# Expert biases loaded and split ahead of the first gather, two weight units asked for at the end of w_o, six idle products in one place

## The chip, the cores and the metric

The kernel runs on one core of a Trainium2 chip. Times are device microseconds (us) from the start of an execution to its end; three timed executions are given by their median. A second, profiled execution leaves the trace that is read here.

## What is computed

One layer of a decoder trunk on 512 tokens and 16 meta tokens with 1024 columns: a mixer (a convolution branch and a gated recurrence, put together and multiplied by `w_o`), then a mixture of experts, then a norm. The change lies at the border of the two, and in the expert part only the biases and the first loads are touched:

```python
h = h + mixer_block(...)                       # ends with (mixed branches) @ w_o
u = rmsnorm(h, g_ffn)
logits = u @ w_router + b_router               # 32 experts
top_val, top_idx = lax.top_k(logits, 4)
gates = softmax(top_val)
# every expert e, on the rows that chose it:
gu = x[rows of e] @ w_gu[e] + b_gu[e]
hdn = (clip(up) + 1) * (gate * sigmoid(1.702 * gate))
y[rows of e] += gate_of_row * (hdn @ w_dn[e] + b_dn[e])
```

## The kernel before

Everything is float32, and each large product is made of three float32r products: a weight tile is split into a high part (a copy to float32r on ScalarE, `weights_hi`) and a low part (the difference, on VectorE, `weights_lo`), and TensorE adds high by high, high by low and low by high (lines 906 to 908).

**The expert part** goes over 32 experts in a loop. An expert's weights come in units of 1 MB: eight for gate and up, four for down. Twelve raw buffers (`raw_weights0` to `11`, slots of a ring) take the loads that SyncE (SP) asks for, and four buffers hold high parts. So a unit passes SP's load, ScalarE's `split_hi`, VectorE's `split_lo` and the 12 matmuls of TensorE in that order; `unit_used` counts the units that TensorE is done with and frees a high buffer four units later and a raw buffer twelve later. Rows of an expert (up to 96) are fetched from memory by an indirect DMA of GpSimd (the gather) into `expert_rows`, turned by eight transposes (`turn_x`, line 563), copied out as `expert_rows_t_hi` (ScalarE, line 1268) and `expert_rows_t_lo` (VectorE, line 1833), and then `gate_up` can start.

**Ahead of the loop** lies the routing. After the products with `w_o` (lines 805 to 807, the semaphore `wo_done` counts them) the last tile of rows is normed, stored by GpSimd to memory (`u_rows`, line 491), multiplied by the router's weights (line 824), and VectorE picks the four experts (lines 1730 to 1738, `member` is `members_ready`). TensorE counts ranks (lines 841 and 846), VectorE makes one-hot slots of them (1742), TensorE makes the table of rows by expert (852), VectorE turns that into indices (1803 to 1809, `table_ready`), and GpSimd sends the first gather. GpSimd then signals `first_gather_sent`, for which VectorE waits ahead of its first weight split.

**Products without a reader.** `keep_busy(n)` issues n float32 products of 128x512 into banks that nobody reads; the trace shows each as two matmul records (line 880). There are two such products between the table of the first three tiles and the last ranks, one after the last ranks, and five after the table.

**The biases** of all experts (32 rows of 3072) are loaded twice, to partitions 0 to 31 and 32 to 63 of `bias_raw`; ScalarE makes the high part of all 64 (line 1306) and VectorE the low part of the second 32 (line 1794) in `bias_hi_lo`. They enter a gate-and-up product by one matmul for each bank, in the last of the eight units (line 921). `bias_raw` lies where raw buffers 10 and 11 lie, so SP waits for `bias_lo` ahead of the load of unit 10.

**SP's order** before: units 0 to 3 of expert 0 (their buffers are free early), a wait for the first gather, four bias loads, units 4 to 9, the wait for `bias_lo`, units 10 and on.

Of the kernel before, what the change touches and what calls it, by code (L numbers as in the profile page):

```python
# [19 lines left out]
F32 = mybir.dt.float32  # L20
# [52 lines left out]
def hybrid_block(nc, x, meta_tokens, lb_logits, g_mix, w_in, w_dw, b_dw, ln_g, ln_b, w_conv_out,  # L73
# [3 lines left out]
    with ctx:  # L77
# [4 lines left out]
        def at(name, shape, dt, offset):  # L82
            return nc.alloc_sbuf_tensor_at(name, [P, *shape], dt, offset=offset)
# [144 lines left out]
        b_raw = at("bias_raw", [3 * D], F32, C0 + 32768)  # L228
# [27 lines left out]
        def sem(name):  # L256
            if name not in sems:
                sems[name] = ctx.enter_context(nc.semaphore(name))
            return sems[name]
# [52 lines left out]
        def _(sp):  # L312
# [81 lines left out]
            sp.wait_ge(sem("gathered"), 16)  # L394
# [3 lines left out]
            for u in range(SPL, GU_U):  # L398
                load_unit(u, u, gu_src(0, u))
            for u in range(2):  # L400
                load_unit(GU_U + u, GU_U + u, gu_src(1, u))
            sp.wait_ge(sem("bias_lo"), 1)
# [155 lines left out]
        def _(pe):  # L558
# [318 lines left out]
            def keep_busy(count):  # L877

                for n in range(count):
                    mm(ps[:, 2 + n % 2, :], lhsT=ones[:], rhs=h_sb[:, n % NT, 0:512], start=True, stop=True)  # L880
# [4 lines left out]
            keep_busy(2)  # L885
            last_ranks([NT - 1])
            keep_busy(1)
# [58 lines left out]
            def experts(r):  # L946
# [3 lines left out]
                if isinstance(r, int):  # L950
                    keep_busy(5)
# [45 lines left out]
        def _(act):  # L997
# [289 lines left out]
            def experts_act(r):  # L1287
# [12 lines left out]
                for q in range(SPL if isinstance(r, int) else 2, GU_U + SPL - 1):  # L1300
                    peeled(q)
                    if isinstance(r, int) and q == SPL:
                        slots_wide(r)
                    if isinstance(r, int) and q == SPL + 1:
                        act.wait_ge(sem("bias_landed"), 64)
                        A(b_hl[0:64, :], b_raw[0:64, :], ACT.Copy).then_inc(sem("bias_hi"), 1)
# [41 lines left out]
            for u in range(2, SPL):  # L1348
                split_hi(16, u, u, first=True)
# [17 lines left out]
        def _(dve):  # L1367
# [456 lines left out]
            def split_lo(n, s):  # L1824

                dve.wait_ge(sem("hi_done"), n + 1)
                TT(w_lo[s % RAW][:], raw[s % RAW][:], w_hi[:, s % SPL, :].bitcast(F32),  # L1827
                   ALU.subtract).then_inc(sem("lo_done"), 1)
# [35 lines left out]
            def experts_dve(r):  # L1864
# [10 lines left out]
                for q in range(2):  # L1875
                    split_lo(unit + q, q)
                xt_lo_out(base)
                for q in range(2, SPL):
                    split_lo(unit + q, q)
# [6 lines left out]
                if isinstance(r, int):  # L1886
                    bias_low()
# [92 lines left out]
```

## Time and profile before

| | us |
|---|---|
| median of three timed executions | 1837.47 (1836.41 to 1838.27) |
| profiled execution | 1834.72 |
| its span, first to last instruction | 1833.0 |
| TensorE busy | 1790.6 (98% of the span) |
| VectorE busy | 1574.7 (86%) |
| ScalarE busy | 1154.9 (63%) |
| GpSimd busy | 188.1 (10%) |
| moved by DMA | 485.07 MB, 265 GB/s on the mean |

TensorE is busy nearly all of the time, so a change counts where TensorE waits or does what nobody reads. The mixer ends at about 641 us of the span, the routing runs from there to the first gather at 654.53 us, and the expert loop ends at about 1806 us. All rows below are from the stretch between 640 and 800 us but for those that show the loop as a whole and the end.

### The profile page before, as it was taken

The numbers are of one execution on the slowest core, as the hardware profiler recorded it, in microseconds if no ns is written. First come the engines' busy times: TensorE is split into PE (matmuls) and PEld (weight loads), VectorE is DVE, ScalarE is ACT, GpSimd is POOL, SyncE is SP. The second block draws the span as 40 slices with busy tenths as digits, with TensorE's granted clock in tenths as the row PEclk, the third lists the DMA queues.
The fourth block names the chain that finished last, engine by engine and source line by source line (L and its number), as shares of the span: only waits on it lengthen the run. The fifth ranks groups of instructions, "written<-read, shape, count | busy, mean of one in ns | idle before, by whom it ended". The sixth has DMA issues, their size and how long they took to land.

```text
span 1833.0 us, 26637 instructions
## 1 busy us (share of the span) xinstructions
PE 1790.6 (98%) x9208; PEld 1371.3 (75%) x9208; DVE 1574.7 (86%) x1492; ACT 1154.9 (63%) x893; POOL 188.1 (10%) x168
## 2 busy tenths in 40 slices
PE   6999999999999989999999999999999999999996
PEld 6899999998778857677777777777777777777773
DVE  5898889988966378999989989998998999999994
ACT  5434555446453166777777777777777777777773
POOL 2000000000000010311211111121121111112000
PEclk9999999999999989999999999999999999999996
DMA  4222222222145169999999999999999999999963
GB/s 134 82 71 79 69 80 70 78 69 70 46 146 188 68 230 366 399 393 400 402 394 385 382 379 380 369 374 383 362 377 377 374 371 375 383 360 382 373 254 110
DMA packets 170386, 485.07 MB, mean 265 GB/s; under 512 B 12215, under 2 KB 94135, under 8 KB 137518
## 3 DMA queue, kind: packets, MB, share of 16 engines
q1 hardware_dynamic: 162606, 461.52, 66.5%
q0 software_dynamic: 7744, 23.08, 5.7%
q8 instruction: 22, 0.36, 0.1%
q14 instruction: 14, 0.11, 0.0%
HBM read 469.88 MB, written 18.87 MB: 267 GB/s over the span
## 4 chain that ended last, share of the span: by engine, by line
PE 87%; DVE 7%; DMA 3%; ACT 1%; issue 1%; SPq 0%; ACTq 0%; DVEq 0%; POOLq 0%
PE ps L906 18%; PE ps L907 18%; PE ps L908 18%; PE ps L602 17%; PE ps L563 3%; PE ps L740 2%; PE ps L630 2%; PE ps L921 2%; DMA raw_weights<-in_w_down_dram 1%; DVE mixer_weights_lo L1421 1%; DVE conv_out_fm L1523 1%; DVE conv_odd_taps L1523 1%; PE ps L805 1%; PE ps L807 1%; PE ps L806 1%
## 5 line engine op out<-in xcount | busy, mean ns | idle before, releaser
L1827 DVE TENSOR_TENSOR weights_lo<-raw_weights,weights_hi 128x2048 fp32r<-128x2048 f32 x384 | 870.3, 2287 | 96.7 <-ACT weights_hi L1241 94.8
L1241 ACT ACTIVATE weights_hi<-raw_weights 128x2048 fp32r<-128x2048 f32 x384 | 732.8, 1917 | 246.2 <-PE ps L908 222.4
L906 PE MATMUL ps<-weights_hi,expert_rows_t_hi 128*96 128x512 f32 x1024 | 404.3, 395 | 4.2 <-issue 2.2
L907 PE MATMUL ps<-weights_lo,expert_rows_t_hi 128*96 128x512 f32 x1024 | 402.2, 393 | 0.0
L908 PE MATMUL ps<-weights_hi,expert_rows_t_lo 128*96 128x512 f32 x1024 | 401.8, 392 | 0.0
L906 PEld LDWEIGHTS ps<-weights_hi,expert_rows_t_hi 128*96 128x96 f32 x1024 | 165.7, 162 | 73.6 <-issue 3.5
L908 PEld LDWEIGHTS ps<-weights_hi,expert_rows_t_lo 128*96 128x96 f32 x1024 | 165.7, 162 | 70.9
L907 PEld LDWEIGHTS ps<-weights_lo,expert_rows_t_hi 128*96 128x96 f32 x1024 | 165.9, 162 | 68.3
L602 PE MATMUL ps<-u_hi,mixer_weights_hi 128*128 128x264 f32 (+1 forms) x752 | 206.8, 329 | 2.4 <-DVE q_fm L1454 1.6
L906 PE MATMUL ps<-weights_hi,hidden_t_hi 128*96 128x512 f32 x512 | 203.1, 397 | 2.3 <-DVE hidden_t_lo L1833 2.3
L602 PE MATMUL ps<-u_lo,mixer_weights_hi 128*128 128x264 f32 (+1 forms) x752 | 201.9, 322 | 0.0
L602 PE MATMUL ps<-u_hi,mixer_weights_lo 128*128 128x264 f32 (+1 forms) x752 | 201.6, 322 | 0.0
L908 PE MATMUL ps<-weights_hi,hidden_t_lo 128*96 128x512 f32 x512 | 201.1, 393 | 0.0
L907 PE MATMUL ps<-weights_lo,hidden_t_hi 128*96 128x512 f32 x512 | 201.1, 393 | 0.0
L1105 ACT ACTIVATE mixer_weights_hi<-mixer_weights 128x1024 fp32r<-128x1024 f32 x64 | 67.7, 1057 | 160.5 <-DMA mixer_weights<-in_w_in_dram 149.5
L1421 DVE TENSOR_TENSOR mixer_weights_lo<-mixer_weights,mixer_weights_hi 128x1024 fp32r<-128x1024 f32 x79 | 95.8, 1221 | 49.9 <-ACT mixer_weights_hi L1105 40.5
L602 PEld LDWEIGHTS ps<-u_hi,mixer_weights_hi 128*128 128x128 f32 x752 | 125.2, 188 | 14.7 <-DVE q_fm L1454 1.8
L602 PEld LDWEIGHTS ps<-u_lo,mixer_weights_hi 128*128 128x128 f32 x752 | 124.9, 188 | 11.5 <-issue 1.4
L602 PEld LDWEIGHTS ps<-u_hi,mixer_weights_lo 128*128 128x128 f32 x752 | 124.9, 188 | 10.9
L906 PEld LDWEIGHTS ps<-weights_hi,hidden_t_hi 128*96 128x96 f32 x512 | 82.9, 162 | 36.0 <-DVE hidden_t_lo L1833 2.5
L908 PEld LDWEIGHTS ps<-weights_hi,hidden_t_lo 128*96 128x96 f32 x512 | 82.9, 162 | 35.5
L907 PEld LDWEIGHTS ps<-weights_lo,hidden_t_hi 128*96 128x96 f32 x512 | 83.0, 162 | 33.3
(295 smaller groups left out, 2103.7 us busy)
## 6 DMA issues: line engine op xcount, KB each, us to landing
raw_weights<-in_w_gate_up_dram SPq DMA_DIRECT2D x256, 1024.0 KB, 8.1
raw_weights<-in_w_down_dram SPq DMA_DIRECT2D x128, 1024.0 KB, 8.3
mixer_weights<-in_w_in_dram SPq DMA_DIRECT2D x64, 512.0 KB, 4.1
mixer_weights<-in_w_conv_out_dram SPq DMA_DIRECT2D x8, 512.0 KB, 4.6
w_o_half<-in_w_o_dram SPq DMA_DIRECT2D x2, 2048.0 KB, 10.4
mixer_weights<-in_w_rnn_out_dram SPq DMA_DIRECT2D x7, 512.0 KB, 5.4
x_sb<-in_x_dram SPq DMA_DIRECT2D x4, 512.0 KB, 5.4
h_tm<-in_x_dram SPq DMA_DIRECT2D x1, 2048.0 KB, 16.5
```

Source lines behind the costliest of these rows:

```text
L563: return pe.transpose(out, in_, ident[0:n, 0:n])
L602: last = mm(bank, lhsT=w[s % MW][:, k, :], rhs=t[:, k, tok], start=k == 0 and w is wm_hi and t is u_hi, stop=k == KD - 1 and w is wm_lo)
L630: last = mm(SC[bank][0:rows, (n % 2) * 256 + c * 64:(n % 2) * 256 + (c + 1) * 64].rearrange("p (b m) -> p b m", m=LEVELS[n]), lhsT=keys, r ...
L740: last = mm(ps[:, j % 4, :], lhsT=w[:, k, :], rhs=t[:, k * SEQ:(k + 1) * SEQ], start=k == 0 and w is w_high and t is hi, stop=k == KD - 1 ...
L906: mm(out, lhsT=hi[:, k, 0:SLOTS], rhs=w_hi[:, s % SPL, w], start=start, stop=False)
L907: mm(out, lhsT=hi[:, k, 0:SLOTS], rhs=w_lo[s % RAW][:, w], start=False, stop=False)
L908: return mm(out, lhsT=lo[:, k, 0:SLOTS], rhs=w_hi[:, s % SPL, w], start=False, stop=stop)
L921: last = mm(ps[0:SLOTS, j, :], lhsT=sel_g[:, 0:SLOTS], rhs=b_hl[:, j * 512:(j + 1) * 512], start=False, stop=True)
L1105: A(wm_hi[s % MW][:], wm[s % MW][:], ACT.Copy).then_inc(sem("mixer_hi"), 1)
L1241: A(w_hi[:, s % SPL, :], raw[s % RAW][:], ACT.Copy).then_inc(sem("hi_done"), 1)
L1421: TT(wm_lo[s % MW][:], wm[s % MW][:], wm_hi[s % MW][:].bitcast(F32), ALU.subtract).then_inc(sem("mixer_lo"), 1)
L1827: TT(w_lo[s % RAW][:], raw[s % RAW][:], w_hi[:, s % SPL, :].bitcast(F32), ALU.subtract).then_inc(sem("lo_done"), 1)
```

## The change

The biases get a home of their own: `bias_raw` moves to the place of three expert tiles that are not written until the first gate-and-up product is done. SP asks for them right behind units 0 to 3, waits for `wo_done`, asks for units 4 and 5, waits for the gather, and asks for units 6 to 11 with no wait for `bias_lo`. ScalarE makes the biases' high part ahead of its split of unit 2, and splits unit 3 behind the copy of the turned rows rather than ahead of it. VectorE makes the biases' low part between the splits of units 0 and 1, ahead of `expert_rows_t_lo`, and splits unit 1 behind that. The two readerless products ahead of the last ranks and the one behind them go; the five behind the table become six.

```diff
-        b_raw = at("bias_raw", [3 * D], F32, C0 + 32768)
+        b_raw = at("bias_raw", [3 * D], F32, W0 + 20480)
...
             for u in range(SPL):
                 load_unit(u, u, gu_src(0, u))
 
-            sp.wait_ge(sem("gathered"), 16)
             for c in range(2):
                 sp.dma_start(b_raw[E * c:E * c + E, 0:2 * D], b_gate_up[0]).then_inc(sem("bias_landed"), 16)
                 sp.dma_start(b_raw[E * c:E * c + E, 2 * D:3 * D], b_down[0]).then_inc(sem("bias_landed"), 16)
-            for u in range(SPL, GU_U):
+            sp.wait_ge(sem("wo_done"), 2 * NT)
+            for u in range(SPL, SPL + 2):
+                load_unit(u, u, gu_src(0, u))
+            sp.wait_ge(sem("gathered"), 16)
+            for u in range(SPL + 2, GU_U):
                 load_unit(u, u, gu_src(0, u))
             for u in range(2):
                 load_unit(GU_U + u, GU_U + u, gu_src(1, u))
-            sp.wait_ge(sem("bias_lo"), 1)
...
-            keep_busy(2)
             last_ranks([NT - 1])
-            keep_busy(1)
...
                 if isinstance(r, int):
-                    keep_busy(5)
+                    keep_busy(6)
...
-                for q in range(SPL if isinstance(r, int) else 2, GU_U + SPL - 1):
+                for q in range(SPL - 1 if isinstance(r, int) else 2, GU_U + SPL - 1):
                     peeled(q)
                     if isinstance(r, int) and q == SPL:
                         slots_wide(r)
-                    if isinstance(r, int) and q == SPL + 1:
-                        act.wait_ge(sem("bias_landed"), 64)
-                        A(b_hl[0:64, :], b_raw[0:64, :], ACT.Copy).then_inc(sem("bias_hi"), 1)
...
-            for u in range(2, SPL):
-                split_hi(16, u, u, first=True)
+            act.wait_ge(sem("bias_landed"), 64)
+            A(b_hl[0:64, :], b_raw[0:64, :], ACT.Copy).then_inc(sem("bias_hi"), 1)
+            split_hi(16, 2, 2, first=True)
             act.wait_ge(sem("u2_kept"), 1)
...
-                for q in range(2):
-                    split_lo(unit + q, q)
+                split_lo(unit, 0)
+                if isinstance(r, int):
+                    bias_low()
                 xt_lo_out(base)
-                for q in range(2, SPL):
+                for q in range(1, SPL):
                     split_lo(unit + q, q)
...
                 for q in range(SPL, SPL + 2):
                     split_lo(unit + q, q)
-                if isinstance(r, int):
-                    bias_low()
                 select(sel_g, 0, "selg_ready")
```

In the two lists of each pair below the line numbers differ by a few, since lines are added and taken away above them. On TensorE, from the table of the third tile to the turn of the first gathered rows, before (`member` by `strictly_before` are the last ranks, `slot_one_hot` by `rows_by_expert` the table, `h_tm` by `ones` the products without a reader):

```order
L880 MATMUL ps<-h_tm,ones 128x512 x2
L841 MATMUL ps<-member,strictly_before 128x32 [waits h_ready,members_ready]
L846 MATMUL ps<-member,ones 128x32
L880 MATMUL ps<-h_tm,ones 128x512
L852 MATMUL ps<-rows_by_expert,slot_one_hot 96x32 [waits slots_ready]
L852 MATMUL ps<-rows_by_expert,slot_one_hot 96x32 x3
L880 MATMUL ps<-h_tm,ones 128x512 x5
L563 MATMUL ps<-ident,expert_rows 128x96 [waits gathered,table_ready]
```

and now:

```order
L843 MATMUL ps<-member,strictly_before 128x32 [waits h_ready,members_ready]
L848 MATMUL ps<-member,ones 128x32
L854 MATMUL ps<-rows_by_expert,slot_one_hot 96x32 [waits slots_ready]
L854 MATMUL ps<-rows_by_expert,slot_one_hot 96x32 x3
L882 MATMUL ps<-h_tm,ones 128x512 x6
L565 MATMUL ps<-ident,expert_rows 128x96 [waits gathered,table_ready]
```

Three products are gone from ahead of the table, and one more stands behind it. On VectorE, from the routing's last step to the first gate values, before:

```order
L1827 TENSOR_TENSOR weights_lo_178<-raw_weights_166,weights_hi 128x2048 [waits hi_done,first_gather_sent]
L1827 TENSOR_TENSOR weights_lo_179<-raw_weights_167,weights_hi 128x2048 [waits hi_done]
L1833 TENSOR_TENSOR expert_rows_t_lo<-ps,expert_rows_t_hi 128x8x96 [waits xhi_ready,x_turned]
L1827 TENSOR_TENSOR weights_lo_180<-raw_weights_168,weights_hi 128x2048 [waits hi_done]
L1827 TENSOR_TENSOR weights_lo_181<-raw_weights_169,weights_hi 128x2048 [waits hi_done]
```

and now (`bias_hi_lo` stood before behind the split of unit 5):

```order
L1825 TENSOR_TENSOR weights_lo_178<-raw_weights_166,weights_hi 128x2048 [waits hi_done,first_gather_sent]
L1792 TENSOR_TENSOR bias_hi_lo<-bias_raw,bias_hi_lo 32x3072 [waits bias_hi]
L1831 TENSOR_TENSOR expert_rows_t_lo<-ps,expert_rows_t_hi 128x8x96 [waits xhi_ready,x_turned]
L1825 TENSOR_TENSOR weights_lo_179<-raw_weights_167,weights_hi 128x2048 [waits hi_done]
L1825 TENSOR_TENSOR weights_lo_180<-raw_weights_168,weights_hi 128x2048 [waits hi_done]
L1825 TENSOR_TENSOR weights_lo_181<-raw_weights_169,weights_hi 128x2048 [waits hi_done]
```

The biases' low part takes the place of unit 1's split ahead of the turned rows. On SP, from the biases to unit 10, now (`raw_weights_166` is buffer 0, so 170 is buffer 4 and 176 is buffer 10):

```order
L395 DMA bias_raw<-in_b_gate_up_dram 32x2048
L396 DMA bias_raw<-in_b_down_dram 32x1024
L395 DMA bias_raw<-in_b_gate_up_dram 32x2048
L396 DMA bias_raw<-in_b_down_dram 32x1024
L360 DMA raw_weights_170<-in_w_gate_up_dram 128x2048 [waits wo_done]
L360 DMA raw_weights_171<-in_w_gate_up_dram 128x2048
L360 DMA raw_weights_172<-in_w_gate_up_dram 128x2048 [waits gathered]
L360 DMA raw_weights_173<-in_w_gate_up_dram 128x2048
L360 DMA raw_weights_174<-in_w_gate_up_dram 128x2048
L360 DMA raw_weights_175<-in_w_gate_up_dram 128x2048
L360 DMA raw_weights_176<-in_w_gate_up_dram 128x2048
```

Before, the first of these rows waited for `gathered` and the last for `bias_lo`.

## Rows read from the trace of the kernel before

**Rows 1.** The page's chain that ended last: shares of the span by engine.

```profile
PE 87%; DVE 7%; DMA 3%; ACT 1%; issue 1%; SPq 0%; ACTq 0%; DVEq 0%; POOLq 0%
```

**Rows 2.** Stretches: start:end, length, each engine's busy us (instructions), PEclk, DMA share, GB/s.

```profile
750.00:800.00 50.00, 49.64 (x232) 34.98 (x231) 47.66 (x28) 37.43 (x24) 14.14 (x6) 1.00 1.02 395
800.00:1700.00 900.00, 900.00 (x4175) 639.88 (x4174) 823.82 (x458) 665.39 (x408) 141.21 (x102) 1.00 1.01 380
```

**Rows 3.** Waits of SP's queue, 700 to 1800 us: total us, times, longest.

```profile
SPq L300 <- PE ps L908: 688.4, 316, 3.0
```

**Rows 4.** The chain in order of time, 650 to 690 us: start, us, what.

```profile
654.53 4.10 DMA expert_rows<-u_rows,gather_rows
...
660.88 11.40 DMA raw_weights<-in_w_gate_up_dram
...
674.13 2.77 ACT bias_hi_lo L1306
676.92 3.35 DVE bias_hi_lo L1794
...
684.86 0.23 PE ps L908
```

**Rows 5.** TensorE's instructions in order of time: start, us, what, [idle before, what ended it].

```profile
647.16 3.65 PE L880 MATMUL ps<-h_tm,ones 128*128 128x512 f32 x4
650.61 0.36 PE L841 MATMUL ps<-member,strictly_before 128*128 128x32 f32 x2
...
652.46 4.54 PE L880 MATMUL ps<-h_tm,ones 128*128 128x512 f32 x10
658.77 0.85 PE L563 MATMUL ps<-ident,expert_rows 96*128 96x96 f32 x8 [1.77 <-DMA expert_rows<-u_rows,gather_rows]
661.80 0.71 PE L906 MATMUL ps<-weights_hi,expert_rows_t_hi 128*96 128x512 f32 x1 [2.18 <-issue]
...
682.76 0.48 PE L906 MATMUL ps<-weights_hi,expert_rows_t_hi 128*96 128x512 f32 x1 [1.42 <-DVE weights_lo L1827]
...
689.07 0.39 PE L921 MATMUL ps<-bias_hi_lo,select_gate_up 128*96 128x512 f32 x1
```

**Rows 6.** VectorE's instructions in order of time, the routing's end and the first splits.

```profile
648.17 0.37 DVE L1736 TENSOR_REDUCE member<-one_hot 128x32 f32<-128x128 f32 x1
...
651.00 0.29 DVE L1749 TENSOR_TENSOR rank_in_chosen<-one_hot,ps 128x128 f32<-128x128 f32 x1 [2.17 <-PE ps L841]
...
653.30 0.18 DVE L1809 TENSOR_SCALAR gather_rows<-scatter_rows 96x32 int32<-96x32 int32 x1
...
655.63 4.49 DVE L1827 TENSOR_TENSOR weights_lo<-raw_weights,weights_hi 128x2048 fp32r<-128x2048 f32 x2 [1.60 <-POOLq L535]
660.63 0.96 DVE L1833 TENSOR_TENSOR expert_rows_t_lo<-ps,expert_rows_t_hi 128x768 fp32r<-128x768 f32 x1 [0.50 <-ACT expert_rows_t_hi L1268]
```

**Rows 7.** GpSimd's last store of normed rows and its first gather.

```profile
646.70 0.53 POOL L491 DMA_DIRECT2D u_rows<-u_tm  x1 [4.43 <-DVE u_tm L1718]
...
654.53 1.03 POOL L503 DMA_INDIRECT expert_rows<-u_rows,gather_rows  x1 [7.30 <-issue]
```

**Rows 8.** ScalarE's instructions in order of time: splits around the turned rows.

```profile
650.50 5.49 ACT L1241 ACTIVATE weights_hi<-raw_weights 128x2048 fp32r<-128x2048 f32 x3
659.72 0.81 ACT L1268 ACTIVATE expert_rows_t_hi<-ps 128x768 fp32r<-128x768 f32 x1 [3.72 <-PE ps L563]
668.93 1.92 ACT L1241 ACTIVATE weights_hi<-raw_weights 128x2048 fp32r<-128x2048 f32 x1 [8.40 <-DMA raw_weights<-in_w_gate_up_dram]
```

**Rows 9.** The page's DMA issues: count, KB each, median us from issue to landing.

```profile
raw_weights<-in_w_gate_up_dram SPq DMA_DIRECT2D x256, 1024.0 KB, 8.1
...
u_rows<-u_tm POOLq DMA_DIRECT2D x4, 512.0 KB, 3.6
```

**Rows 10.** Stretches as in rows 2, around the border and at the end.

```profile
647.30:650.70 3.40, 3.40 (x7) 1.34 (x6) 1.39 (x8) 1.91 (x5) 0.00 (x0) 0.50 0.39 154
657.60:660.90 3.30, 0.85 (x8) 0.70 (x8) 2.80 (x3) 0.81 (x1) 2.07 (x3) 1.00 0.41 117
661.00:667.70 6.70, 5.90 (x14) 3.98 (x15) 6.11 (x7) 0.00 (x0) 0.48 (x1) 0.50 0.99 295
670.00:676.70 6.70, 6.70 (x31) 4.71 (x30) 4.58 (x2) 6.62 (x4) 0.00 (x0) 1.00 1.01 413
...
1811.60:1825.60 14.00, 14.00 (x16) 5.10 (x16) 6.38 (x7) 4.33 (x9) 0.00 (x0) 0.50 0.54 197
```

## The prediction

> **What bounds the kernel now.** I read the page's chain first: TensorE holds 87% of it, DMA 3% and VectorE 7% [rows 1]. Then the stretches of the expert loop: from 800 to 1700 us TensorE is busy in all of the 900 us, at the full clock [rows 2]. The DMA engines are busy there too (share 1.01), so the next question is who waits for whom, and the list of SP's waits answers it: the loads wait for TensorE to free a buffer, 688.4 us in 316 waits [rows 3]. The loop is thus paced by TensorE, and a start of the loop that is earlier by some time ends it earlier by the same. What is left to win lies ahead of the loop's pace, between 647 and 690 us, and there the chain in order of time names what TensorE waits for: the gather of 4.10 us, a weight load, the biases' high part of 2.77 us and their low part of 3.35 us [rows 4], and behind these the split that TensorE waits for at 682.76 us [rows 5].
>
> The sum is made for the profiled execution, 1834.72 us with a span of 1833.0 us; the median of the timed ones is 2.75 us more. I take the change in us from the trace and apply it to the median.
>
> **The first gate-and-up product ends at 689.46 us before** (689.07 and 0.39, [rows 5]). It is 100 matmuls: 8 units of 12, and 4 for the biases. At the full clock one follows the other in 0.23 us [rows 4], so 23.0 us. From its start at 661.80 us it would end at 684.8; the rest is time at half clock at its begin (14 matmuls in 6.70 us, of which 5.9 busy, where a later stretch of that length has 31, [rows 10]), about 2.8 us, and the wait ahead of unit 6, 1.42 us idle and some 0.2 us of a pipeline that starts anew.
>
> **Step 1, the last ranks.** `member` is there at 648.54 us (648.17 and 0.37, [rows 6]), but the ranks start at 650.61 us, since two products without a reader fill 647.16 to 650.6 us [rows 5]; VectorE waits 2.17 us for them [rows 6]. With the two gone the ranks start at about 648.6 us, 2.0 us earlier. They, and the table's last four matmuls, then fall into the stretch of half clock from 647.3 to 650.7 us [rows 10], which I charge 0.2 us; nothing or 0.4 us are the ends. The third product taken away stood in a time in which TensorE waited for VectorE anyway: nothing. So indices at 651.7 us instead of 653.48 us, the gather sent at 652.7 us instead of 654.53 us [rows 6, 7], and landed 4.10 us later, at 656.8 us [rows 4].
>
> **Step 2, six products behind the table.** They start at 650.65 us instead of 652.46 us, and here I expect most of step 1 to be lost. Before, the clock stood at half when the two products ran, and was full again after them; four records took 3.65 us, and the ten that came later 4.54 us, 0.45 us each [rows 5, 10]. Now TensorE idles from 647.2 to 648.6 us and again to 650.2 us, so I take the clock to be at half when the six start, and the first four of their 12 records to bring it back: 3.65 us and 8 x 0.454 = 3.63 us, 7.3 us, to 657.95 us. The turn of the rows then starts at 658.0 us and not at 656.9 us, when the rows are there; before it was 658.77 us [rows 5]. The ends: all at full clock 5.45 us, done at 656.1 us and hidden by the gather; all at half 10.95 us, done at 661.6 us.
>
> **Step 3, from the turn to the start.** Before it takes 3.03 us from the turn to the first product (658.77 to 661.80 us, [rows 5]), by ScalarE's 0.81 us and VectorE's 0.96 us [rows 6, 8]. The same now gives 661.05 us, 0.75 us earlier. VectorE must be free for that: it starts 1.1 us after the gather is sent (654.53 to 655.63 us, [rows 6, 7]), so at 653.8 us, splits unit 0 in 2.25 us (half of 4.49, [rows 6]), makes the biases' low part in 3.35 us [rows 4], and is free at 659.4 us, half a microsecond ahead of ScalarE's copy, which ends at 659.9 us. So the 3.35 us that are put ahead of the turned rows are covered by the six products and the gather; without that cover, with the clock full throughout, they would set the start to 660.55 us. ScalarE's high part (2.77 us) stands behind the split of unit 1, which ends at 652.4 us [rows 8], and is done at 655.2 us, ahead of VectorE's need at 656.05 us; its split of unit 2 ends at 657.0 us, ahead of the turned rows. The split of unit 3, now behind these, is wanted 8 us later.
>
> **Step 4, the product itself.** The gap between the last busy product and the first unit was 4.8 us (657.0 to 661.8 us) and shrinks to 3.1 us. Before, the clock fell in it, after a stretch of 3.3 us with 0.85 us of transposes, and was at half for 6.7 us [rows 10]. I cannot tell from this trace whether it falls now; the ends are no loss and the 2.8 us of before. The shorter of the two half-clock stretches at the border lasted 3.4 us [rows 10], and I take one like it: 1.7 us.
>
> **Step 5, the biases and loads leave the path.** Unit 4 was asked for after the gather and the four bias loads, and ScalarE waited 8.40 us for it, to 668.93 us [rows 8]; then came the two bias steps of 2.77 and 3.35 us. Now units 4 and 5 are asked for at 641.3 us and the biases have long been there. VectorE splits unit 1 at 660.9 us and the next ones 2.25 us apart, with 1.2 us of gates after unit 3, and gets to the low part of unit 4 by 671.3 us (TensorE wants it at 673.7 us) and of unit 6 by 676.0 us (wanted at 679.2 us). No wait is left in TensorE's eight units, and the nearest thing behind it is unit 2, 0.9 us ahead were the clock full throughout.
>
> So the product ends at 661.05 + 23.0 + 1.7 = 685.75 us, 3.7 us earlier than 689.46 us. The rest runs in the same order as before. SP asks for units 10 and 11 some 20 us earlier, since its wait for `bias_lo` is gone, and for the 2 MB of units 4 and 5 while the DMA engines are idle; so the loads are further ahead when the loop sets in. Between 750 and 800 us TensorE lost 0.36 us to late splits [rows 2], and I let that go: 4.1 us in all, 0.22%. On the median that is **1833.4 us**.
>
> **The rivals.** (a) *The two loads hold up the store.* GpSimd's last store of rows is sent at 646.70 us [rows 7], just as 2 MB for units 4 and 5 are on the way, and the gather must wait for it. The four stores land after 3.6 us on the median, a load in a full queue after 8.1 us [rows 9]. With 8.1 us the store is there at 654.8 us and the gather goes at 655.2 us; start at 662.5 us, gap as long as before and 2.8 us of half clock, end at 688.2 us: with the 0.36 us 1.6 us won, 1835.9 us. Against it: 2 MB at the 395 GB/s of the loop [rows 2] take 5.3 us from about 642 us, so they are through when the store's data start. The Trainium skill ("DMA: Bandwidth & Descriptors", Issuing engines are not separate DMA queues) says that copies started by different engines run on the same 16 DMA engines and interleave, which is this rival's rule; no row of before has a store beside a load.
> (b) *The clock stays low.* This is the one that ends above the time of before. With the products gone TensorE is nearly idle from 647.2 to 650.6 us. If all six products run at half clock, they end at 661.6 us, the first unit starts at 664.65 us, 2.85 us later than before, and with 2.8 us of half clock it ends at 690.4 us: 1838.1 us. It decides as soon as more than nine of the 12 records run at half and the first units do too. That the clock can stay at half under a row of products is seen at the end of the kernel: 16 of them run for 14.00 us at 0.50 [rows 10], though these have 64 rows only. If the first gate-and-up product did that for more than about 12 us, the kernel would be over 0.2% slower. For the other course speaks that the products of 647.16 us, of the very same form, were followed by a full clock. The Trainium skill ("TensorE: Matmul & The Clock Gate", Why this matters for your kernels) asks to leave no idle gaps between bursts of matmuls, since the clock falls to half in them; by that, taking the products out from ahead of the ranks is the wrong direction, and this rival is what it costs at worst.
> (c) *The clock never falls in the new gap.* Then step 2 is hidden by the gather, the start is VectorE's 660.55 us, and the end 683.55 us: 5.9 us and the 0.36 us, 1831.2 us.
> (d) *The loop gives it back*, being paced by the DMA engines after all (share 1.01, [rows 2]): 1837.1 us. Against it stand 316 waits of the loads for TensorE [rows 3].
>
> **How the numbers follow.** My forecast has 0.60, (a) 0.12, (b) 0.07, (c) 0.15, (d) 0.06. The forecast's own range goes from 1832.2 us (no half clock in step 4) to 1834.5 us (2.8 us there). The range that I give reaches down to (c) at 1831.2 us and up beyond (a) to 1836.0 us, and leaves out (b), (d) and some of the edges. A measurement of this kernel tells about 0.2%, 3.7 us, from no change; the bound is 1833.8 us, close to my forecast. Of the forecast's 0.60 I put 0.36 below it and 0.24 above; with (c) this is 0.51 faster. Same is 0.24, (a), (d) and 0.04 of (b): 0.46. Slower has the 0.03 of (b) in which the first product stays at half.
>
> **What would show it.** Ranks at about 648.6 us and the gather sent near 652.7 us show step 1, and a gather at 655 us rival (a). The length of the six products (5.5, 7.3 or 11 us) tells step 2 and rival (b) apart, and the clock from 661 to 668 us step 4. No idle time of TensorE ahead of unit 6 and no wait of ScalarE for unit 4 show step 5. The first gate-and-up product should end at about 685.8 us and the loop as much earlier. The forecast is wrong if that end is earlier by the sum and the loop's end is not, or if VectorE's low part of the biases ends after the turned rows and holds the start.

## The result, and the profile after

| | before | after | ratio (95% interval) |
|---|---|---|---|
| first comparison, 5 executions each | 1838.01 | 1829.52 | 0.9957 (0.9942 to 0.9971) |
| second comparison (e5), 20 and 5 | 1836.86 | 1830.0 | 0.9965 (0.9951 to 0.9978) |
| profiled execution | 1834.72 | 1830.02 | |

The change makes the kernel faster by 0.43% in the first comparison and 0.35% in the second: by these ratios 7.9 us and 6.4 us. The forecast was 1833.4 us, 4.1 us less, with a range down to 1831.2 us. The direction was right, the size too small by a third to a half, and the time fell below the range. Two slow executions of before, 5044.45 and 9003.85 us, came up beside e9 to e11 and stand in none of the comparisons.

The two profiled executions differ by 4.7 us only, since the first was a quick one of before. In the profile of after the last product with `w_o` ends 1.18 us later (642.43 us and not 641.25 us), behind a part of the program that the change does not touch. So the border is counted below from the end of the last product with `w_o` to the end of the first gate-and-up product.

The chain's shares, to set beside [rows 1]:

```profile
PE 91%; DVE 6%; ACT 1%; DMA 1%; issue 1%; SPq 0%; ACTq 0%; DVEq 0%
```

TensorE's instructions in order of time, for [rows 5]:

```profile
649.77 0.64 PE L843 MATMUL ps<-member,strictly_before 128*128 128x32 f32 x2 [1.28 <-DVE member L1734]
...
651.70 0.50 PE L854 MATMUL ps<-rows_by_expert,slot_one_hot 128*96 128x32 f16 x4 [0.86 <-DVE slot_one_hot L1740]
652.04 7.00 PE L882 MATMUL ps<-h_tm,ones 128*128 128x512 f32 x12
658.88 0.82 PE L565 MATMUL ps<-ident,expert_rows 96*128 96x96 f32 x8
662.10 0.70 PE L906 MATMUL ps<-weights_hi,expert_rows_t_hi 128*96 128x512 f32 x1 [2.39 <-issue]
...
686.49 0.39 PE L921 MATMUL ps<-bias_hi_lo,select_gate_up 128*96 128x512 f32 x1
```

VectorE's, for [rows 6]:

```profile
649.35 0.37 DVE L1734 TENSOR_REDUCE member<-one_hot 128x32 f32<-128x128 f32 x1
...
655.23 2.29 DVE L1825 TENSOR_TENSOR weights_lo<-raw_weights,weights_hi 128x2048 fp32r<-128x2048 f32 x1 [1.60 <-POOLq L537]
657.55 3.35 DVE L1792 TENSOR_TENSOR bias_hi_lo<-bias_raw,bias_hi_lo 32x3072 fp32r<-32x3072 f32 x1
660.93 0.96 DVE L1831 TENSOR_TENSOR expert_rows_t_lo<-ps,expert_rows_t_hi 128x768 fp32r<-128x768 f32 x1
```

GpSimd's gather, for [rows 7], and ScalarE's copy of the turned rows and split of unit 4, for [rows 8]:

```profile
654.13 1.03 POOL L505 DMA_INDIRECT expert_rows<-u_rows,gather_rows  x1 [5.71 <-issue]
```

```profile
659.80 0.81 ACT L1268 ACTIVATE expert_rows_t_hi<-ps 128x768 fp32r<-128x768 f32 x1 [1.78 <-PE ps L565]
...
666.74 1.92 ACT L1241 ACTIVATE weights_hi<-raw_weights 128x2048 fp32r<-128x2048 f32 x1 [4.33 <-PE ps L908]
```

Stretches, with the columns of [rows 2] and [rows 10]:

```profile
648.60:655.30 6.70, 4.66 (x12) 2.76 (x13) 3.72 (x18) 5.23 (x5) 1.09 (x2) 0.50 0.26 103
655.50:662.10 6.60, 4.21 (x17) 2.09 (x16) 6.54 (x4) 4.82 (x4) 4.54 (x3) 1.00 0.59 196
662.30:665.50 3.20, 3.20 (x8) 2.09 (x8) 3.20 (x2) 0.12 (x1) 0.00 (x0) 0.50 0.99 417
...
700.00:800.00 100.00, 100.00 (x462) 70.99 (x461) 91.78 (x53) 73.87 (x46) 11.91 (x9) 1.00 0.98 376
```

The last of these stretches before the change:

```profile
700.00:800.00 100.00, 99.64 (x459) 70.41 (x458) 90.85 (x52) 72.32 (x45) 19.41 (x9) 1.00 0.99 382
```

What to see: the ranks wait for `member` only; the six products run first at half and then at full clock, 7.00 us; ScalarE waits for TensorE and no longer for a load ahead of unit 4; between the first unit and the last bias matmul TensorE has no wait; and between 700 and 800 us it is busy throughout, where before it lost 0.36 us.

The same points in all profiled executions, in us from the end of the last product with `w_o`, worked out from TensorE's and GpSimd's instructions in order of time. "Unit 6" is the start of the unit that TensorE waits for before the change, the seventh of the eight (they count from 0). "Loss": from the second product's end on, each expert takes 35.37 us from one gate-and-up product to the next where nothing waits; the column has what the ways from the second to the third and from the third to the fourth product took beyond that. From the first product to the second it is 27.5 us, but 29.1 us in e3 and e8.

| | gather sent | first unit starts | unit 6 starts | first product ends | loss |
|---|---|---|---|---|---|
| before | 13.29 | 20.55 | 41.51 | 48.22 | 0.63 |
| e1, before again | 14.76 | 22.06 | 42.37 | 49.07 | 2.64 |
| e2, products alone | 11.70 | 19.67 | 40.01 | 48.26 | 0.60 |
| e3, biases and loads alone | 14.82 | 22.79 | 41.96 | 48.56 | 0 |
| e6, before, SP's wait moved | 13.29 | 20.53 | 41.35 | 48.05 | 0 |
| e9, home alone | 11.59 | 18.86 | 39.98 | 48.25 | 0 |
| e12, home and products | 12.70 | 20.81 | 42.37 | 50.39 | 0 |
| after | 11.70 | 19.67 | 37.85 | 44.46 | 0 |
| e5, after again | 13.36 | 22.47 | 39.08 | 45.69 | 0 |
| e4, units 4 and 5 late | 11.70 | 19.75 | 37.95 | 44.55 | 0.35 |
| e7, after, SP's wait moved | 11.71 | 19.89 | 38.08 | 44.69 | 0 |
| e8, gap filled | 12.98 | 20.96 | 37.57 | 44.17 | 0 |
| e10, bias step behind | 12.48 | 20.81 | 39.00 | 45.61 | 0 |
| e11, no products | 11.70 | 19.67 | 38.26 | 44.87 | 0 |

### The profile page after: what moved, and what is told of

Same layout as the page of the kernel before. It is cut to its first block, busy times and chain, and to the rows that moved or that the text cites. A ratio compares the mean times of both kernels' runs of the same rounds, so it can differ in the third digit from the quotient of the medians.

```text
span 1828.3 us, 26629 instructions
## 1 busy us (share of the span) xinstructions
PE 1787.4 (98%) x9204; PEld 1371.9 (75%) x9204; DVE 1574.7 (86%) x1492; ACT 1155.4 (63%) x893; POOL 180.8 (10%) x168
## 4 chain that ended last, share of the span: by engine, by line
PE 91%; DVE 6%; ACT 1%; DMA 1%; issue 1%; SPq 0%; ACTq 0%; DVEq 0%
PE ps L906 19%; PE ps L907 19%; PE ps L908 19%; PE ps L604 17%; PE ps L565 3%; PE ps L742 2%; PE ps L632 2%; PE ps L921 2%; DVE mixer_weights_lo L1419 1%; DVE conv_out_fm L1521 1%; DVE conv_odd_taps L1521 1%; PE ps L807 1%; PE ps L809 1%; PE ps L808 1%; PE ps L992 1%
```

## The experiments

Every time is compared with the kernel before on the same chip. One execution of the same kernel differs from the next by several us (before: 1832.34 to 1839.49 us over the 33 executions beside e1), so a difference of 1 us between two medians says little. Gains in us are worked out from the ratios. Three ideas stood against each other: C, that the clock falls at other moments in most executions of before; L, that before loses time in the loop because its loads come late; P, that the profiled execution of before was quick in the mixer or at the end. Theory S, of the later runs, adds them up by what the first runs showed.

**e1, before again.** No edit.

> The kernel before, unchanged, for a second profiled execution. The first one was 3 us quicker than the median of the timed ones, and in it the first gate-and-up product ended 48.2 us after the last w_o product. Theory C (clock): in most executions the clock falls at other moments of the border, and before loses 3 to 4 us more there: a profiled execution of 1837 us or more has 51 us or more between these two points. Theory L (loads): the border is as in the first profile (48 to 49 us), and TensorE idles 2 us or more for late loads between 700 and 800 us. Theory P: both are as in the first profile, and the 3 us lie in the mixer or at the end of the kernel.

1836.6 us, ratio 1.0005 (0.9995 to 1.0015) against before, as it must be. Its profiled execution took 1836.58 us, 1.9 us more than the first. 0.85 us of that are in the border: here the clock was at half from 645 us on and not from 647.3 us, so the router's products ran in it too (2.82 us and not 1.97 us), and the gather went 1.5 us later. 2.0 us more went in the second and third expert. Stretch, ScalarE and TensorE of e1:

```profile
700.00:800.00 100.00, 98.22 (x450) 68.86 (x449) 88.83 (x52) 71.08 (x45) 19.73 (x9) 1.00 0.99 379
```

```profile
724.04 1.92 ACT L1241 ACTIVATE weights_hi<-raw_weights 128x2048 fp32r<-128x2048 f32 x1 [3.69 <-DMA raw_weights<-in_w_gate_up_dram]
```

```profile
729.51 0.44 PE L906 MATMUL ps<-weights_hi,expert_rows_t_hi 128*96 128x512 f32 x1 [1.01 <-DVE expert_rows_t_lo L1833]
...
732.89 0.48 PE L906 MATMUL ps<-weights_hi,expert_rows_t_hi 128*96 128x512 f32 x1 [0.41 <-DVE weights_lo L1827]
```

ScalarE waits 3.69 us for the first unit of the third expert; VectorE's split of that unit stands ahead of its copy of the turned rows, so it hands the delay on, and TensorE waits. That is L in kind, though 1.8 us of idle time and not 2; C has a share that is smaller than it said; the two do not exclude one another. P has no share: in e1 the last product with `w_o` ends 1.0 us earlier than in the first profile, and what follows the last gate-and-up product is as long (54.2 us).

**e2, the products alone, and e3, the rest alone.**

```diff
-            keep_busy(2)
             last_ranks([NT - 1])
-            keep_busy(1)
...
-                    keep_busy(5)
+                    keep_busy(6)
```

> The kernel before with only the products without a reader moved (none ahead of the last ranks and none behind them, six behind the table). The gather goes 1.6 to 2.0 us earlier; the biases and unit 4 still hang on it, so the first product ends as much earlier. The working of the prediction gives 1.8 us less than before (1836.2 us). Theory C gives the same 1.8 us or less, since the loads' chain and not the clock ends the product here. Theory L gives 1.8 us.

e3 is the kernel after with these three lines put back.

> The kernel after with the products without a reader as before (two and one around the last ranks, five behind the table). The gather goes as before, the biases' low part holds the first unit to 662.4 us, and the first product ends at about 688.4 us. The working of the prediction gives 1.1 us at the border and 0.4 us in the loop: 1836.5 us. Theory C gives 3 us or more, since the chain of loads is what made the slower executions of before. Theory L gives 5 us or more, and all of it shows as TensorE's idle time of before between 700 and 800 us that is gone.

e2: 1834.11 us, ratio 0.9992 (0.9982 to 1.0002). e3: 1834.18 us, 0.9989 (0.9979 to 0.9999). That is 1.5 us (at most 3.3) and 2.0 us (at most 3.9); e4 below, which has both and ran on the same chip, has 5.5 us (3.7 to 7.2). So the whole is worth more than either part, though the intervals of e3 and e4 just touch. Whether it is worth more than their sum these times do not tell.

In e2 the gather goes 1.6 us earlier, and unit 6 starts 1.5 us earlier, but TensorE still waits for it, and behind that wait the clock was at half for about 3.4 us, where in before it was full. TensorE's row and the stretch behind it, in e2:

```profile
682.55 0.47 PE L904 MATMUL ps<-weights_hi,expert_rows_t_hi 128*96 128x512 f32 x1 [1.98 <-DVE weights_lo L1825]
```

```profile
683.20:686.40 3.20, 3.20 (x9) 2.08 (x8) 3.20 (x2) 0.78 (x1) 0.00 (x0) 0.50 0.99 415
```

That costs 1.5 us (matmuls 0.43 us apart and not 0.23 us), and the first product ends at 48.26 us as before. My expectation that it would end earlier by as much as the gather was wrong here. The clock fell behind this wait in three of the six profiles that have the wait (e2, e9, e12, not before, e1, e6); in the eight without it TensorE ran on at the full clock there. In e3 there is no wait for unit 6, but the gather goes at 14.82 us, as late as in e1, VectorE holds the first unit to 22.79 us, and the first units run at half clock.

**e4, units 4 and 5 asked for with the others.**

```diff
-            sp.wait_ge(sem("wo_done"), 2 * NT)
-            for u in range(SPL, SPL + 2):
-                load_unit(u, u, gu_src(0, u))
             sp.wait_ge(sem("gathered"), 16)
-            for u in range(SPL + 2, GU_U):
+            for u in range(SPL, GU_U):
```

> The kernel after with units 4 and 5 asked for after the gather, with units 6 to 11. Unit 4 then lands some 8.5 us after the gather, at 666 us, about when ScalarE can take it (666.7 us in the profile of after). The working of the prediction and theory C give the time of after, 1829.5 us, or up to 1 us more. Theory L, in which the lead of the loads is worth the time, gives 1832 us or more.

1829.76 us, 0.9970 (0.9961 to 0.9980): the time of after. The border is the same (44.55 us), and so is the gather's moment. Asking for the two units early is worth nothing that can be measured, and L's 1832 us or more did not come about.

**e5, after again.** No edit.

> The kernel after, unchanged, on the same chip as the others here, for the size of the change on more executions. The first comparison (5 executions of each) gave 8.5 us, while before spreads from 1832 to 1840 us over 45 executions of another chip. Theory S (sum of three terms: border 3.8 to 4.6 us, loads in the loop 0.6 to 2.6 us, clock at the loop's end up to 1.6 us in some executions of before): 6.0 us less than before, with the profile showing a border of 44 to 45 us and full expert times of 35.4 us from the second expert on. The prediction's sum: 4.1 us.

1830.0 us, 0.9965 (0.9951 to 0.9978). Full expert times from the first on, and a border of 45.69 us, a little longer than S had it: the gather went 1.7 us later than in after and the six products took 8.37 us, mostly at half clock, while the first units ran at the full clock. The interval, 4.0 to 9.0 us, holds S's 6.0 us and the prediction's 4.1 us.

**e6 and e7, SP's wait for the stored rows behind the loop, in before and in after.**

```diff
                     for i in range(NT):
                         sp.dma_start(h_rows_d[:, i], h_sb[:, i]).then_inc(sem("h_stored"), 16)
-                    sp.wait_ge(sem("h_stored"), 16 * NT)
-                    sp.dma_start(gfin_bc[:], ...)
...
                 for v in range(DN_U):
                     load_unit(base + PASS_U - DN_U + v, ...)
+                if isinstance(r, int):
+                    sp.wait_ge(sem("h_stored"), 16 * NT)
+                    sp.dma_start(gfin_bc[:], ...)
```

> The kernel before with SP's wait for the stored rows, and the load of the final gain behind it, moved from ahead of expert 2's loads to behind the loop. Theory S: expert 2's loads are then asked for some 10 us earlier, no expert takes longer than 35.4 us (36.0 to 37.3 us in the profiles of before), and 0.6 to 2.6 us are won, about 1.6 us on the median. If the loss in the loop came of the clock or of the DMA engines' rate and not of SP's wait, the expert times stay at 36 to 37 us and nothing is won.

> The kernel after with the same move of SP's wait. Theory S: its loads are early enough already, so nothing is won (within 0.5 us of after). If the wait costs the loop anything but late loads, for one in the queue of the DMA engines, 1 us or more.

e6: 1834.4 us, 0.9991 (0.9981 to 1.0000). SP's queue, and the stretch from 700 to 800 us:

```profile
702.22 15.50 SPq L360 DMA_DIRECT2D raw_weights<-in_w_gate_up_dram  x8
```

```profile
700.00:800.00 100.00, 100.00 (x462) 71.01 (x461) 91.65 (x53) 73.03 (x46) 11.91 (x9) 1.00 1.02 398
```

The loads of the third expert are asked for at 702.22 us and not at 716.65 us, no expert takes more than 35.4 us, and TensorE loses nothing. So SP's wait is what made the loads late. By the ratio it is worth 1.7 us, by the medians 2.5 us, with zero at the edge of the interval. e7: 1830.94 us, 0.9968 (0.9958 to 0.9978), the time of after: there the wait costs nothing.

**e8, the idle gap filled.** Five products ahead of the turn of the rows, two behind it:

```diff
-                    keep_busy(6)
+                    keep_busy(5)
...
                 turn_x(base)
+                if isinstance(r, int):
+                    keep_busy(2)
```

> The kernel after with five readerless products ahead of the turn of the gathered rows, not six, and two behind it, where TensorE idles 2.4 us in the profile of after and the clock then stands at half for 3.4 us (662.2 to 665.6 us). If the idle gap is what lowers the clock, it stays full there and the first gate-and-up product ends 1.5 to 1.7 us earlier: about 1828 us. If the clock falls for another reason, or the start of the first unit is moved by the two products, the time is that of after or up to 1 us more.

1830.6 us, 0.9967 (0.9954 to 0.9979): not faster. In its profile the clock was full from 657.3 to 691.2 us, as hoped, and the first product ended at 44.17 us, the earliest of all; but it then fell in the second product, behind 32 small matmuls and 0.28 us of idle time, where in the profile of after it stayed full:

```profile
691.40:694.70 3.30, 3.30 (x10) 2.18 (x9) 3.30 (x2) 1.91 (x1) 0.00 (x0) 0.55 1.05 356
```

From the first product to the second it took 29.08 us, and in after 27.55 us: 1.5 us lost there, outside the columns of the table. In this execution the half-clock stretch moved and was not saved; that it always does is not shown.

**e9, the home alone.** Before with `bias_raw` at its new place and without SP's wait for `bias_lo`:

```diff
-        b_raw = at("bias_raw", [3 * D], F32, C0 + 32768)
+        b_raw = at("bias_raw", [3 * D], F32, W0 + 20480)
...
-            sp.wait_ge(sem("bias_lo"), 1)
```

> The kernel before with only the new home of the biases, and with it without SP's wait for the biases' low part ahead of unit 10. The bias loads stay behind the gather, the two bias steps where they were. The border keeps its 48 to 49 us, since the same steps hang on the gather. Theory S with SP's wait as what delays the loop: the DMA engines lose their lull at 680 us, some 2 us, the loss in experts 1 and 2 falls from 0.6 to 2.6 us to under 0.7 us, and the time by about 1 us. Rival: the early lead comes from the loads of units 4 and 5 and the earlier gather alone, and nothing is won here.

1834.78 us, 0.9993 (0.9984 to 1.0002): by the time alone this is no proof. The profile is clearer: SP is through with its wait at 712.17 us (before: 715.89 us), and the loss in the loop is gone. That the border is as long as before (48.25 us) is in part chance: all products with and without a reader ran at the full clock up to the gather, which went at 11.59 us, and 1.6 us were lost again at half clock behind the wait for unit 6.

**e10, VectorE's bias step back behind unit 5.**

```diff
-                split_lo(unit, 0)
-                if isinstance(r, int):
-                    bias_low()
+                for q in range(2):
+                    split_lo(unit + q, q)
                 xt_lo_out(base)
-                for q in range(1, SPL):
+                for q in range(2, SPL):
                     split_lo(unit + q, q)
...
                 for q in range(SPL, SPL + 2):
                     split_lo(unit + q, q)
+                if isinstance(r, int):
+                    bias_low()
```

> The kernel after with VectorE's low part of the biases back behind the split of unit 5, and unit 1's split back ahead of the turned rows, as VectorE had them before; the loads and ScalarE's order stay as after. By the prediction's working VectorE's place ahead of the turned rows was free, since the six products and the gather covered it, and the place behind costs little too, as VectorE is 3 us ahead there: the time of after or up to 1 us more. Rival: VectorE's order is a part of the gain by itself, and TensorE waits for unit 6 again by 1 us or more (1.4 to 2.2 us before), so 1.5 us or more above after.

1831.44 us, 0.9972 (0.9960 to 0.9983), within what one can tell from after. TensorE does not wait for unit 6. The step's place in VectorE's order is not what counts; what is left is that it no longer hangs on a load behind the gather. ScalarE's new order was not tried by itself.

**e11, after without the six products.**

```diff
-                if isinstance(r, int):
-                    keep_busy(6)
```

> The kernel after without the six products. VectorE then sets the first unit to 7.9 us after the gather is sent (the same as with them or 0.5 us earlier), and the clock is at half from the routing into the first units. If the products are worth their place, the half-clock stretch reaches 5 us or more into the first units and costs 2.5 us, against 1.7 us with them: about 1 us slower than after. If the clock falls in the gap behind them anyway, the time is that of after within 0.5 us.

1830.36 us, 0.9971 (0.9960 to 0.9983): within some 2 us the time of after. Stretches and TensorE:

```profile
648.50:665.40 16.90, 7.65 (x28) 5.63 (x29) 13.96 (x18) 10.57 (x8) 5.71 (x4) 0.51 0.55 200
665.60:680.00 14.40, 14.40 (x65) 10.07 (x64) 13.00 (x11) 11.30 (x7) 0.00 (x0) 1.00 1.01 400
```

```profile
656.92 1.51 PE L565 MATMUL ps<-ident,expert_rows 96*128 96x96 f32 x8 [6.11 <-DMA expert_rows<-u_rows,gather_rows]
660.71 0.71 PE L906 MATMUL ps<-weights_hi,expert_rows_t_hi 128*96 128x512 f32 x1 [2.27 <-issue]
```

The clock stays at half for 17 us, the first unit starts at the same 19.67 us (VectorE sets it), and the units are at half for 4.3 us (660.7 to 665.0 us) where with the products it was 3.4 us.

**e12, the home and the products.** e2 and e9 together, the bias loads and steps where before has them.

> The kernel before with the new home of the biases (no wait for their low part ahead of unit 10) and the moved readerless products, but with the bias loads still behind the gather and both bias steps where they were: the two parts that were worth about 1.6 us each when alone. If the parts are terms of their own, 3.2 us less than before; what then lacks to after (some 3 us) is the biases' loads and steps off the chain that hangs on the gather. The border should be 46.5 to 48.3 us in the profile, with TensorE's wait for unit 6 still there, and no loss in experts 1 and 2. If the order of the bias steps is worth nothing by itself, the time is that of after.

1834.16 us, 0.9989 (0.9979 to 0.9999), so 2.0 us (0.2 to 3.9) where the sum of the two parts was 3.2 us. No loss in the loop, but the border is 50.39 us, longer than I expected, with a longer wait for unit 6 and 2.7 us at half clock behind it:

```profile
682.90 0.74 PE L903 MATMUL ps<-weights_hi,expert_rows_t_hi 128*96 128x512 f32 x1 [3.15 <-DVE weights_lo L1824]
```

In this profile the earlier gather (12.70 us) brought nothing, as unit 6 started no earlier than in e1. What this kernel lacks to after, about 4 us, is the biases' loads and steps off the chain behind the gather. By the times alone the two parts may still add up.

## Why the prediction was right in kind and wrong in size

**The border came out as worked, in part by chance.** In the two profiled executions it shrank from 48.22 to 44.46 us, 3.76 us, where the sum had 3.7 us. Four profiles with the order of before in it (before, e1, e6, e9) have 48.4 us on the mean, four with that of after (after, e4, e5, e7) 44.85 us: 3.55 us. But within one order it varies by 1 us and more with the clock (44.46 and 45.69 us for after itself), so a hit to 0.1 us is luck.

Step 1: the ranks start 2.02 us earlier, as worked; the half clock costs 0.4 us and not 0.2 us, and the gather is sent 1.6 us earlier, not 1.8 us. How much this step is worth hangs on where the clock stands at half: with the products in place the gather went at 11.59 (e9) to 14.82 us (e3), without them at 11.70 to 13.36 us (e5). Rival (a) fell: the gather goes at 11.70 us with units 4 and 5 early (after) and late (e4). The Trainium skill ("DMA: Bandwidth & Descriptors", Issuing engines are not separate DMA queues) has the rule beside it, that copies issued by different engines share the 16 DMA engines. These runs don't speak against it, as the gather goes at the same moment with the 2 MB and without; they show no delay from it. The prediction's remark that no row of before has a store beside a load was wrong, as the next part shows.

Step 2: 7.00 us for the six products against 7.3 us, and a turn at 16.45 us, 1.07 us earlier than before (0.75 us expected).

Step 3: VectorE was said to be free half a microsecond ahead of ScalarE's copy. It is not: its bias step ends at 660.90 us, ScalarE's copy at 660.61 us, and VectorE holds the first unit, the second of the signs of being wrong that the prediction names. It costs little: the low part of the turned rows starts 0.32 us behind ScalarE's copy, before it was 0.10 us, and the unit's start still came 0.88 us earlier (0.75 us expected).

Step 4: the clock fell in the gap and stood at half for 3.4 us, as chosen; the choice was a guess between the ends, and in e5 the first units ran at the full clock. Rival (b) did not come about: the six products took 7.00 us and not 10.95 us. The Trainium skill ("TensorE: Matmul & The Clock Gate", Why this matters for your kernels) advises against longer idle gaps between bursts of matmuls, as the clock falls to half in them. The trace has such a fall behind the idle 2.39 us ahead of the first unit (0.50 from 662.3 to 665.5 us); but filling that gap made the kernel no faster (e8).

Step 5: no wait of TensorE ahead of unit 6, and none of ScalarE for the load of unit 4. Its reason was half wrong: the early request for units 4 and 5 is worth nothing that can be measured (e4).

**The step that failed is the loop's term at the end of the sum, and with it the way from the trace to the median.** "Between 750 and 800 us TensorE lost 0.36 us to late splits, and I let that go" took the loss of one execution for the loss of the kernel. It is 0.63 us with the restart in that execution, 2.64 us in e1, and 1.7 us by e6's ratio. Even rival (c), the best case, had only the 0.36 us for the loop, and so the range ended at 1831.2 us. I had looked at the idle time and not at what made it: before, SP waits for its stores of the rows ahead of the loads of the third expert, and these stores stand among loads. The list of DMA issues of before had a row that said how slow that is, 15.3 us for a store of the size that [rows 9] has at 3.6 us:

```profile
h_rows_and_spare<-h_tm SPq DMA_DIRECT2D x4, 512.0 KB, 15.3
```

SP's queue before:

```profile
690.05 11.47 SPq L414 DMA_DIRECT2D h_rows_and_spare<-h_tm  x4
715.89 0.33 SPq L416 DMA_DIRECT2D g_final_bc<-in_g_final_dram  x1
716.65 5.04 SPq L360 DMA_DIRECT2D raw_weights<-in_w_gate_up_dram  x8
```

and after:

```profile
687.40 3.00 SPq L416 DMA_DIRECT2D h_rows_and_spare<-h_tm  x4
705.74 0.33 SPq L418 DMA_DIRECT2D g_final_bc<-in_g_final_dram  x1
706.49 8.51 SPq L360 DMA_DIRECT2D raw_weights<-in_w_gate_up_dram  x8
```

The wait behind the last store is 14 to 15 us in both; what differs is that the four stores are asked for over 11.47 us before and over 3.00 us now. The loads of the third expert go 10 us earlier, and the whole loss is gone. That the stores were held up by the loads let go at 680 us by `bias_lo` is argued and not shown; e9, without that wait, has 8.18 us for them. I wrote that the loads get "further ahead" and gave it no price beyond the 0.36 us, though ScalarE's waits for gate-and-up loads between 690 and 800 us were in the trace (8.7 us in 8 waits) and the profiled execution was 2.75 us quicker than the median. That gap was a sign that other executions hold losses that this one does not, and I carried the change over to the median unaltered.

The parts that are shown, 3.6 us of the border and 0.6 to 2.6 us of the loop, make 4.2 to 6.2 us. The second comparison has 4.0 to 9.0 us, the first 5.3 to 10.7 us, so what may be left lies within their noise. Two figures on record speak for a small rest. First, e6 and e7 both have SP's wait moved and differ by the change alone; by their ratios it is worth 4.2 us there, near the border, and with the 1.7 us of e6 this makes 5.9 us of the second comparison's 6.4 us. Second, the record has the mean granted clock of every timed execution (1 is full speed). At 0.990 the 22 executions of before (with e1) took 1835.05 us on the mean and the 6 of after (with e5) 1829.74 us, 5.3 us less, which is the border and the 1.7 us together; over all executions (97 and 10, of several chips) the mean clock is 0.9895 and 0.9898, so little of the gain can come of more clock. The quickest executions on one chip, 1832.34 us of before and 1828.44 us of the order of after (e4), are 3.9 us apart, close to the border alone.

The 4.7 us between the two profiles are the border's 3.76 us, the loop's 0.63 us and 1.6 us at the end of the loop, less 1.2 us in the mixer. The third of these is not the change's. In the first profile the clock stood at half there for 3.4 us behind a wait of 2.33 us (9 matmuls in a stretch in which a full clock has 15):

```profile
1794.30:1797.50 3.20, 3.20 (x9) 2.13 (x8) 3.20 (x2) 0.97 (x1) 0.00 (x0) 0.50 0.59 108
```

Five of the fourteen profiles have this: before, e1 and e12, but also e7 and e10, which have the order of after. Whether before has it more often cannot be told from so few. Rival (c) did not come about, nor did (d): TensorE paces the loop in every profile.

## What to carry to other kernels

A queue that waits for its own stores holds every load behind that wait; ask of each such wait when the next load behind it is needed, and price it from several executions. A wait of TensorE can cost more than its idle time: behind the wait for unit 6 the clock fell in three of six profiles, 1.0 to 1.6 us more, so taking such a wait away also takes away that chance. And when the profiled execution is off the median by two thirds of what the change is forecast to be worth (2.75 of 4.1 us), look for the reason before carrying a sum from one to the other.

## What the runs showed that I had not expected

Products without a reader behind the table were worth nothing that can be measured: with none at all the clock was at half for 17 us, up to 665.0 us, and the time was the same (e11), and with the gap behind them filled the clock fell later (e8). And executions of one and the same kernel spread over 7 us (1832.34 to 1839.49 us for before), against 2.3 us for after in ten (1828.93 to 1831.2 us). The late loads alone do not make the spread, since e6, which has none, goes from 1830.63 to 1838.31 us, and neither part alone takes it away: e2, e3 and e12 spread over 5.7, 6.7 and 8.6 us, the kernels with all of after or nearly all of it (e4, e7, e8, e10, e11) over 2.1 to 3.8 us. The spread goes with the granted clock on record: in e6 the five executions at 0.990 and 0.991 took 1830.63 to 1833.73 us and the seven at 0.988 and 0.989 1834.21 to 1838.31 us; in before the means run from 1834.2 us at 0.992 (4 executions) to 1839.6 us at 0.987 (3). In which stretch the timed executions lost their clock is not shown, as each kernel has one profile.
